# Two transformer blocks: the second block's gate units turned by VectorE in 32 x 32 blocks, moved between partition groups by ScalarE, and multiplied in SBUF

## The edit

`turn_y` is gone, with its 32 TensorE transposes, its eight uses of `side` banks and the exception in the order. Instead:

- VectorE makes one instruction of 128x1024 per unit (`block_turn`, first in the program of step 356, 360, 364, 368) that turns each 32x32 block in place, from `tmp` into a new view `A_blk` on the memory of `A_hi`. It waits for the SiLU of the unit.
- ScalarE moves the turned blocks to their partition groups: 16 copies of 32x256 per unit (`carry`), into `A_raw` on the memory of `A_lo`. For units 0 to 2 four of them stand right behind the split in each of four consecutive steps (from 356, 360 and 364); for unit 3 eight in step 368 and eight in step 369.
- `gate_y` (steps 360, 364, 368 and 370): VectorE multiplies `A_raw` with `YT` in SBUF by one instruction of 128x1024 ahead of its split, ScalarE makes `A_hi` by one of 128x1024, VectorE `A_lo` by one of 128x1024 behind its split.
- `one_half` and `add_halves` stand behind the split in all steps.

The core of the diff:

```diff
-         "k2": ("turn_qk2",), "y": ("none", "turn_y")}
+         "k2": ("turn_qk2",), "y": ("block", "carry1", "carry2", "carry3", "gate_y")}
...
+        if kind == "y" and j == 3:
+            later = ("block01", "carry23", "gate_y")
...
+GROUPS = {"block": (0,), "carry1": (1,), "carry2": (2,), "carry3": (3,), "block01": (0, 1), "carry23": (2, 3)}
...
+        A_blk = at("setA_blk", "A", 0, [128, 16, 2, 4, 32])
...
             if kind == "out" and j == 0:
-                return s_yl, part + 1
+                return s_yl, kk // 4 + 1
...
+            def carry(u, groups):
+                blk, turned, scale = blocks(u)
+                e.wait_ge(s_bt, BN[u] + 1)
+                to = turned.rearrange("p k (t q n) -> p t k q n", t=2, q=4)
+                fr = blk.rearrange("p k t r n -> p t k r n")
+                for q in groups:
+                    for r in range(4):
+                        e.activation(to[32 * r:32 * r + 32, :, :, q, :], fr[32 * q:32 * q + 32, :, :, r, :], ACT.Copy,
+                                     scale=scale).then_inc(s_bm, 1)
...
-                for job, a in jobs(s):
-                    if job == "att" and a % 2 and gate_turns(s):
-                        one_half((a - 3) // 2)
                 if s < 2:
                     fine(s + 2)
                 elif s + 2 < NS:
                     split(s + 2)
+                for job, a in jobs(s):
+                    if job in GROUPS:
+                        carry(a, GROUPS[job])
...
+                    elif job == "gate_y":
+                        k = 4 * UNITS[a][1]
+                        e.wait_ge(s_yg, UNITS[a][1] + 1)
+                        e.activation(A_hi[:, k:k + 4, :], YT[:, k:k + 4, :], ACT.Copy).then_inc(s_yh, 1)
...
+            def block_turn(u):
+                kind, j = UNITS[u]
+                blk, turned, scale = blocks(u)
+                e.wait_ge(*evacuated(u))
...
+                e.transpose(blk.rearrange("p k t r n -> p t k (r n)"),
+                            tmp_of(u)[:, :, :].rearrange("p t (k n) -> p t k n", k=4)).then_inc(s_bt, 1)
...
             for s in range(NS):
                 for job, a in jobs(s):
+                    if job in ("block", "block01"):
+                        block_turn(a)
+                for job, a in jobs(s):
                     if job == "att" and a < 32 and a % 2:
...
-                    if job == "turn_y" and a < UI["y", 2]:
-                        times_gate(a)
+                    if job == "gate_y":
+                        j = UNITS[a][1]
+                        v = YT[:, 4 * j:4 * j + 4, :]
+                        e.wait_ge(*seen("values", 4 * j + 3))
+                        e.wait_ge(s_bm, 16 * BN[a] + 16)
+                        e.tensor_tensor(v, A_raw[:, 4 * j:4 * j + 4, :], v, ALU.mult).then_inc(s_yg, 1)
...
+                    elif job == "gate_y":
                         j = UNITS[a][1]
...
+                        k = 4 * j
+                        e.wait_ge(s_yh, j + 1)
+                        e.tensor_tensor(A_lo[:, k:k + 4, :], YT[:, k:k + 4, :], asf(A_hi[:, k:k + 4, :]),
+                                        ALU.subtract).then_inc(s_yl, 1)
...
-                        if a % 2 and a >= 3 and not gate_turns(s):
+                        if a % 2 and a >= 3:
                             add_halves((a - 3) // 2)
```

More of the change, by code:

```diff
@@ L110, in jobs @@
     return out
-def gate_turns(s):
-    return any(job == "turn_y" for job, a in jobs(s))
 def side_uses(job, a):
@@ L150 @@
 FN = {}
+BN = {}
+GROUPS = {"block": (0,), "carry1": (1,), "carry2": (2,), "carry3": (3,), "block01": (0, 1), "carry23": (2, 3)}
 def buckets():
@@ L175, in number @@
                 FN[a] = len(FN)
+            if job in ("block", "block01"):
+                BN[a] = len(BN)
     for n, key in enumerate(order):
@@ L355, in two_block_program @@
         s_fl, s_fh, s_fs = sem("s_fl"), sem("s_fh"), sem("s_fs")
+        s_bt, s_bm = sem("s_bt"), sem("s_bm")
         s_mb, s_nm, s_ex = sem("s_mb"), sem("s_nm"), sem("s_ex")
         s_pn, s_ph, s_pl = sem("s_pn"), sem("s_ph"), sem("s_pl")
-        s_vh, s_yv, s_yh, s_yl = sem("s_vh"), sem("s_yv"), sem("s_yh"), sem("s_yl")
+        s_vh, s_yv, s_yg, s_yh, s_yl = (sem(n) for n in ("s_vh", "s_yv", "s_yg", "s_yh", "s_yl"))
         s_var, s_sd, s_rs, s_nmu = sem("s_var"), sem("s_sd"), sem("s_rs"), sem("s_nmu")
@@ L402, in tmp_free @@
                 return evacuated(TMPS[n] + 2)
+            if TMPS[n] in BN:
+                return s_bt, BN[TMPS[n]] + 1
             if TMPS[n] in FN:
@@ L441, in ready, with blocks @@
             if kind == "out" and j == 0:
-                return s_yl, part + 1
+                return s_yl, kk // 4 + 1
             return None
+        def blocks(u):
+            kind, j = UNITS[u]
+            if kind == "y":
+                return A_blk[:, 4 * j:4 * j + 4, :, :, :], A_raw[:, 4 * j:4 * j + 4, :], 1.0
         def set_free(u):
@@ L1148, in add_halves @@
                 c.then_inc(s_read[n % 4], 1)
[L1150 to L1157, removed]
             def flip(u, half):
@@ L1181, in flip @@
                                     src[32 * q:32 * q + 32, :, :, r, :]).then_inc(s_fl, 1)
+            def block_turn(u):
+                kind, j = UNITS[u]
+                blk, turned, scale = blocks(u)
+                e.wait_ge(*evacuated(u))
+                if kind == "y":
+                    e.wait_ge(*set_free(u))
+                    e.wait_ge(s_xf, 2)
+                    e.wait_ge(*full("values", 11 if j < 2 else 15))
+                e.transpose(blk.rearrange("p k t r n -> p t k (r n)"),
+                            tmp_of(u)[:, :, :].rearrange("p t (k n) -> p t k n", k=4)).then_inc(s_bt, 1)
             def finish(t):
@@ L1214, in vector @@
                 for job, a in jobs(s):
-                    if job == "att" and a % 2 and gate_turns(s):
-                        add_halves((a - 3) // 2)
-                for job, a in jobs(s):
-                    if job == "turn_y" and a < UI["y", 2]:
-                        times_gate(a)
+                    if job == "gate_y":
[4 more added lines that the diff above has]
+                        e.tensor_tensor(v, A_raw[:, 4 * j:4 * j + 4, :], v, ALU.mult).then_inc(s_yg, 1)
                     elif job == "flip_split":
@@ L1319, in vector @@
                             e.tensor_tensor(z[:, :, :], z[:, :, :], z1[:, :, :], ALU.add).then_inc(s_cu, 1)
-                    elif job == "turn_y":
+                    elif job == "gate_y":
                         j = UNITS[a][1]
[L1322 to L1328, removed]
+                        k = 4 * j
+                        e.wait_ge(s_yh, j + 1)
+                        e.tensor_tensor(A_lo[:, k:k + 4, :], YT[:, k:k + 4, :], asf(A_hi[:, k:k + 4, :]),
+                                        ALU.subtract).then_inc(s_yl, 1)
                     elif job == "flip":
```

## The program it belongs to

```
ya = merge(_dilated_attention(...)) * silu(ga)
yb = merge(_neighbourhood_attention(...)) * silu(gb)
y = concatenate([ya, yb], axis=-1)
out = einsum('bse,ed->bsd', y, w_out)
x = _layer_norm(DEEPNORM_ALPHA * x + out, ln_gain, ln_bias)
```

## Where the time went without the edit

| | us |
|---|---|
| median of three runs | 2201.37 (2200.49 to 2202.03) |
| the profiled execution | 2202.12 |
| its span in the profile | 2200.3 |
| TensorE busy | 2186.9 (99%) |
| VectorE busy | 1513.8 (69%) |
| ScalarE busy | 991.8 (45%) |
| DMA queue of the weights | 56.3% of 16 engines |

### One profiled run, no edit

The page is one execution under the profiler, slowest core; times in us unless marked ns, Lnnn a source line. Parts: engine busy times, 40 slices in busy tenths (PEclk is TensorE's granted clock), DMA queues, the critical chain, the costliest instruction groups (busy, mean ns, idle before and its releaser), DMA issues.

```text
span 2200.3 us, 24305 instructions
## 1 busy us (share of the span) xinstructions
PE 2186.9 (99%) x10026; PEld 1813.7 (82%) x10026; DVE 1513.8 (69%) x1613; ACT 991.8 (45%) x926; POOL 230.2 (10%) x253
## 2 busy tenths in 40 slices
PE   9999999999999999999999999999999999999998
PEld 7888888888888888888888888888888888888886
DVE  5577648646667747888855764864888687786755
ACT  7454554333333433444433433433444455565543
POOL 1023010000000000000000100000100122353201
PEclk9999999999999999999999999999999999999999
DMA  9555465767877776656565655566556755655663
GB/s 321 190 173 172 155 186 194 227 219 218 245 225 234 220 211 200 236 185 203 180 210 172 210 191 191 180 210 196 191 182 226 244 192 177 192 171 182 229 232 115
DMA packets 217102, 444.89 MB, mean 202 GB/s; under 512 B 9316, under 2 KB 10484, under 8 KB 216096
## 3 DMA queue, kind: packets, MB, share of 16 engines
q1 hardware_dynamic: 206976, 411.07, 56.3%
q0 software_dynamic: 9728, 32.18, 6.1%
q10 hardware_dynamic: 288, 0.10, 0.0%
HBM read 427.08 MB, written 12.06 MB: 200 GB/s over the span
## 4 chain that ended last, share of the span: by engine, by line
PE 92%; DVE 3%; DMA 2%; ACT 1%; issue 1%; POOL 0%; SPq 0%; POOLq 0%; ACTq 0%; DVEq 0%
PE acc L1410 30%; PE acc L1411 29%; PE acc L1412 29%; DMA raw<-in_w_in 2%; DVE setB_raw L1180 1%; DVE wlo L961 1%; ACT whi L697 1%; PE side L1420 1%; PE side L1434 1%; PE side L1498 1%; PE side L1470 1%; PE side L1484 1%; DMA bia<-rb_scratch 0%; DVE setB_lo L1343 0%; POOL bia L591 0%
## 5 line engine op out<-in xcount | busy, mean ns | idle before, releaser
L961 DVE TENSOR_TENSOR wlo<-raw,whi 128x2048 fp32r<-128x2048 f32 x380 | 892.0, 2350 | 519.0 <-ACT whi L697 517.7
L697 ACT ACTIVATE whi<-raw 128x2048 fp32r<-128x2048 f32 x380 | 726.8, 1914 | 694.6 <-PE acc L1412 666.3
L1410 PE MATMUL acc<-whi,setA_lo 128*128 128x512 f32 x1792 | 699.4, 390 | 1.2 <-DVE wlo L961 0.9
L1411 PE MATMUL acc<-wlo,setA_hi 128*128 128x512 f32 x1792 | 697.5, 389 | 0.0
L1412 PE MATMUL acc<-whi,setA_hi 128*128 128x512 f32 x1792 | 697.5, 389 | 0.0
L1410 PE MATMUL acc<-whi,setB_lo 128*128 128x512 f32 x1280 | 501.8, 392 | 0.8 <-DVE setB_lo L1343 0.8
L1411 PE MATMUL acc<-wlo,setB_hi 128*128 128x512 f32 x1280 | 498.8, 390 | 0.0
L1412 PE MATMUL acc<-whi,setB_hi 128*128 128x512 f32 x1280 | 498.4, 389 | 0.0
L1410 PEld LDWEIGHTS acc<-whi,setA_lo 128*128 128x128 f32 x1792 | 336.4, 188 | 72.9 <-DVE wlo L961 2.2
L1412 PEld LDWEIGHTS acc<-whi,setA_hi 128*128 128x128 f32 x1792 | 336.4, 188 | 70.2
L1411 PEld LDWEIGHTS acc<-wlo,setA_hi 128*128 128x128 f32 x1792 | 336.5, 188 | 68.7
(11 more groups left out here) (206 smaller groups left out, 1037.8 us busy)
## 6 DMA issues: line engine op xcount, KB each, us to landing
raw<-in_w_in SPq DMA_DIRECT2D x188, 1024.0 KB, 5.3
raw<-in_w_ffn_up SPq DMA_DIRECT2D x64, 1024.0 KB, 5.2
raw<-in_w_ffn_down SPq DMA_DIRECT2D x64, 1024.0 KB, 5.1
raw<-in_w_gla_out SPq DMA_DIRECT2D x16, 1024.0 KB, 5.1
raw<-in_w_conv_out SPq DMA_DIRECT2D x16, 1024.0 KB, 5.1
raw<-in_w_o SPq DMA_DIRECT2D x16, 1024.0 KB, 5.1
raw<-in_w_out SPq DMA_DIRECT2D x16, 1024.0 KB, 5.1
t_scratch<-t5v POOLq DMA_DIRECT2D x8, 512.0 KB, 7.3
```

The lines of the kernel that those rows point to most:

```text
L697: e.activation(whi[r][:, :, :], raw[r][:, :, :], ACT.Copy).then_inc(s_hi, 1)
L961: e.tensor_tensor(wlo[r][:, :, :], raw[r][:, :, :], asf(whi[r][:, :, :]), ALU.subtract).then_inc(s_lo, 1)
L1410: e.matmul(o, xl, whi[r][:, k, :], start=kk == 0, stop=False)
L1411: e.matmul(o, xh, wlo[r][:, k, :], start=False, stop=False)
```

## Measured

About level: a run takes 0.29% more time than it did.

| | before | after |
|---|---|---|
| median of the runs, us | 2201.09 (2200.45 to 2202.03, 8 runs) | 2207.78 (2206.26 to 2208.86, 8 runs) |
| ratio | | 1.0029 [1.0021, 1.0038] |
| profiled execution, us | 2202.12 | 2207.93 |
| its span, us | 2200.3 | 2206.1 |

What follows compares the result with a forecast made beforehand. TensorE, busy 2186.9 of 2200.3 us, was taken to set the end. Saved turns of 3.5 us against waits of 0.6, 4.4 and 2.0 gave +3.5 on the median 2201.37: 2204.9 us, range 2200.9 to 2208.2.

Steps and rivals of the forecast that it cites:

- The turns: TensorE drops four gate-unit turns, 32 transposes, at 0.88 us each: 3.5 us less, the ceiling of the gain.
- The prices: Durations on the other engines: ScalarE copies 0.425 us each, VectorE's block turn 1.24, its product in SBUF 1.22.
- rivals of overlapping: ScalarE's copies overlap and cost 0.31 us each: sum +0.3 us, 2201.7 us; chance 0.14.
- dearer copies: ScalarE's copies in pieces of 32 elements cost 0.50 us each: sum +5.9 us, 2207.3 us; chance 0.20.
- Place A: Step 358: TensorE waits 0.6 us for VectorE's `add_halves` before writing the scores of head 31.
- Place B: Steps 359 to 362: TensorE waits 4.4 us, first for `probs_lo` behind step 361, then for step 362's split.
- Place C: Steps 368 to 371: TensorE waits 2.0 us at step 371 for the low part of unit 3.
- The sum without the clock: Turns saved plus the three waits: -3.5 + 0.6 + 4.4 + 2.0 = +3.5 us.
- the last rival: TensorE's clock falls behind two breaks (1.6 and 2.4 us) in steps 359 to 362: 5.45 us more, 2210.3; chance 0.04.
- The prediction's own sign: Copies over 0.46 us apart, a block turn over 2 us or clock under 1.00 near 2070 us means above 2206.
- the 0.2% bound: A difference of 4.4 us is about what measurement can tell from no change; bounds at 2197.0 and 2205.8 us.
- the clock's price in the forecast: One step at TensorE's lower clock level costs 5.45 us more, giving 2210.3 us.

Runs made afterwards that it cites:

- moved_both: Changed kernel, same 64 copies and four block turns at other places, unit 3's high and low parts ahead of step 372's split: 2199.59 us, ratio 0.9988.
- four_copies: Changed kernel with four ScalarE copies of 128x256 per unit instead of sixteen of 32x256, move between partition groups left out: 2199.76 us, ratio 0.9994.
- gap_short: Kernel before, VectorE making one whole tile and two quarters of step 362's low part twice, so TensorE's break there grows: 2204.92 us, ratio 1.0015.
- copies_late: Changed kernel with ScalarE's block copies behind the attention's jobs of the step instead of right behind the split: 2210.95 us, ratio 1.004.
- product_late: Changed kernel with VectorE's product of gate units 0 to 2 moved behind its split: 2206.99 us, ratio 1.0026.

## Review

### Why the prediction was right and wrong

- **The turns.** Right: no turns of the gate units are left, and moved_both and four_copies come out where -3.5 us and their remaining waits put them.
- **The prices.** Right. The groups of after for the copies, the block turn and the product:

```profile
L742 ACT ACTIVATE setA_raw<-setA_blk 32x256 f32<-32x256 f32 x64 | 26.5, 414 | 1.5
...
L1198 DVE STREAM_TRANSPOSE setA_blk<-tmp 128x1024 f32<-128x1024 f32 x4 | 5.0, 1245 | 5.3 <-ACT tmp L787 3.5 <-issue 1.8
...
L1241 DVE TENSOR_TENSOR YT<-setA_raw,YT 128x1024 f32<-128x1024 f32 x4 | 4.8, 1202 | 1.3 <-ACT setA_raw L742 1.3
```

  The copies last 0.414 us and start 0.435 apart (from 2064.26 to 2066.00 for four), against 0.425; the block turn takes 1.245 against 1.24; the product 1.20 against 1.22. The rivals of overlapping and of dearer copies (from 0.453 us on) are both out.
- **Place A.** Right in kind, 0.89 us against 0.6. ScalarE's half was done at 2045.8 (2045.39 + 0.38 in its timeline), ahead of the forecast, but VectorE was still at the split, which took 3.03 us instead of 2.29 and ended at 2046.25; that is 0.4 of the 0.89.
- **Place B.** 3.5 us against 4.4 (4.3 by its own terms), right in kind and chain. After runs 0.5 us ahead of the kernel before, on whose clock the forecast stands. With this added, TensorE would have come at 2068.3 (2071.31 less the two waits), 0.6 later than forecast, of which 0.3 is the longer wait at A; and the split was ready at 2071.8, not 2072.05, because ScalarE's SiLU began at 2061.8 and not at 2062.05.
- **Place C.** Right, 2.02 us against 2.0.
- **The sum without the clock.** -3.5 + 6.4 = +2.9 against +3.5.
- **The step that failed** is the answer to the last rival: that the clock would fall got a chance of 0.04, because of one row in which TensorE was idle for five microseconds before it fell. A break of 2.39 us alone brought it down in gap_short, and two of 1.42 and 2.10 in after. The rows of the idle engine at the end of the run were the nearest, but they show one case behind a different past, and they were taken as a bound. The prediction's own sign for this case, a clock under 1.00 near 2070 us and a time above 2206, is what came. The price was too high as well: 2.9 us for 14 of a step's 24 matmuls, against 5.45 for all. With +2.9 for the waits and +2.9 for the clock the time passes the 0.2% bound; without the clock it would have stayed under it.
- **Where luck helped.** The 2207.78 lies in the range because the range was stretched up for dearer copies (2207.3), which did not come; the clock's price in the forecast, 2210.3, lies outside. The median moved by 6.7 us where 3.5 was forecast: the waits came out 0.6 lower than forecast, and a term that the sum had left out put 2.9 on top.
- **What stays open** is why breaks of 2.02 us in after and 2.83 in copies_late, both at step 371, left the clock alone, when one of 2.12 there took it down in product_late, and one of 2.08 at step 358 in copies_late; and how often it falls for a given break.

### What to carry to other kernels

Work taken from the engine that sets the end must be followed through the in-order programs of the engines that receive it, up to the next thing that the first one waits for: here 3.5 us of TensorE's turns became 6.4 us of waits, and the same instructions at other places gained 2.3 us. A break that a sum puts on a busy TensorE is priced twice, with and without a fall of its clock, and the chance of the fall is taken from breaks of that size, and from more than one, and not from one longer stretch in which the clock held. A mean of 46% busy says nothing of an engine that must deliver within a step: look for the idle stretches of its own program, as the 4.74 us ahead of the exponentials that the copies had used.

### What the runs showed of the hardware

- TensorE's granted clock fell to 0.50 (1.2 GHz) behind a single break of 2.39 us and cost 1.7 us behind the break, 2.9 us behind two breaks of 1.42 and 2.10; it stayed at 1.00 behind 1.00 and 1.18 us. Between 2 and 3 us it went either way: it fell behind 2.08 (copies_late) and 2.12 (product_late), and stayed behind 2.02 (after) and 2.83 (copies_late).
- ScalarE's copies of 256 columns start 0.31 us apart on the same partitions and 0.435 apart when the group of the input or of the output changes. Their length goes by the elements of a partition: 0.414 us for 32 partitions, 0.400 for 128.
- VectorE's subtraction of 128x2048 took 3.03 us, in place of 2.29, where it began at 2043.22 beside a GpSimd addition that ran until 2044.10. That this addition is the cause was not tried.
